# State copies behind the expert loop, expert weights in halves, and the last LayerNorm of the second tile partly on ScalarE

**Trace summary.** One profiled execution on the slowest core, in us unless ns is written; L12 is line 12 of the kernel. 1 busy time (PEld: TensorE's weight loads), 2 busy tenths in 40 slices (PEclk: granted clock), 3 DMA queues, 4 the chain that ended last, 5 costly groups with the idle time before them and its releaser, 6 DMA issues.

```text
span 1041.7 us, 12931 instructions
## 1 busy us (share of the span) xinstructions
PE 928.7 (89%) x5206; PEld 486.5 (47%) x5206; DVE 392.7 (38%) x620; ACT 181.3 (17%) x446; POOL 84.2 (8%) x88
## 2 busy tenths in 40 slices
PE   6599999898997999999779999999999999999993
PEld 4485677456885444674535333333333333333331
DVE  2038999696333332157442122112111212122115
ACT  2311222232212120010422011101110111011110
POOL 1202222120001213000020000000000000000000
PEclk9799999998998988699579999999999999999997
DMA  9996899787899999999989999999999999999992
GB/s 307 402 368 243 344 396 394 263 339 260 308 312 418 428 428 383 334 381 364 400 298 393 396 425 424 428 425 425 425 428 429 424 424 429 426 425 426 426 413 102
DMA packets 68793, 392.34 MB, mean 377 GB/s; under 512 B 4570, under 2 KB 11278, under 8 KB 47063
## 3 DMA queue, kind: packets, MB, share of 16 engines
q1 hardware_dynamic: 52160, 295.92, 71.4%
q0 software_dynamic: 9808, 84.03, 20.0%
q10 hardware_dynamic: 6784, 11.82, 3.2%
HBM read 386.03 MB, written 49.71 MB: 418 GB/s over the span
## 4 chain that ended last, share of the span: by engine, by line
PE 51%; DMA 34%; DVE 10%; issue 2%; ACT 1%; SPq 1%; ACTq 0%; DVEq 0%; POOLq 0%
DMA ring<-in_w_exp_up_dram 27%; PE bank L862 13%; PE bank L447 10%; DVE ring L1407 3%; DMA ring<-in_cache_v_pages_dram,pidx 3%; DVE S L1411 3%; PE bank L744 3%; PE bank L457 3%; PE bank L650 2%; DMA ring<-in_w_in_dram 2%; PE bank L880 2%; PE bank L720 2%; PE bank L889 1%; DMA ring<-in_cache_k_pages_dram,pidx 1%; PE bank L534 1%
## 5 line engine op out<-in xcount | busy, mean ns | idle before, releaser
L862 PE MATMUL bank<-ring,hT 128*64 128x512 f32 x1024 | 228.4, 598 | 15.9 <-DMA ring<-in_w_exp_up_dram 14.7
L862 PEld LDWEIGHTS bank<-ring,hT 128*64 128x64 f32 x1024 | 85.8, 137 | 156.7 <-issue 156.7
L447 PE MATMUL bank<-hT,ring 128*128 128x264 f32 x576 | 141.5, 404 | 3.1 <-DMA ring<-in_w_in_dram 3.1
L880 PE MATMUL bank<-ring,hT 128*64 128x512 f32 x512 | 118.6, 604 | 19.5 <-DVE hT L1816 19.5
L447 PEld LDWEIGHTS bank<-hT,ring 128*128 128x128 f32 x576 | 112.4, 199 | 25.2 <-issue 5.4
L1810 DVE TENSOR_TENSOR hT<-hT,bank 128x256 f32<-128x256 f32 x32 | 19.5, 610 | 215.1 <-ACT hT L1319 196.7
L1407 DVE TENSOR_TENSOR ring<-ring,qbc 128x4096 f32<-128x4096 f32 x16 | 70.8, 4428 | 43.0 <-ACTq L970 41.3
L962 ACT ACTIVATE work<-bank 128x512 f32<-128x512 f32 (+6 forms) x86 | 38.0, 451 | 279.2 <-PE bank L880 188.4
L880 PEld LDWEIGHTS bank<-ring,hT 128*64 128x64 f32 x512 | 40.9, 138 | 76.6 <-issue 76.6
L1411 DVE TENSOR_REDUCE S<-ring 128x64 f32<-128x4096 f32 x16 | 70.6, 4414 | 0.3
L889 PE MATMUL bank<-S,work 64*128 64x512 f32 x256 | 63.6, 615 | 1.5 <-ACT work L962 1.5
(11 more groups left out here) (368 smaller groups left out, 879.6 us busy)
## 6 DMA issues: line engine op xcount, KB each, us to landing
ring<-in_w_exp_up_dram SPq DMA_DIRECT2D x32, 2048.0 KB, 21.7
ring<-in_w_exp_down_dram SPq DMA_DIRECT2D x32, 2048.0 KB, 20.1
ring<-in_w_exp_gate_dram SPq DMA_DIRECT2D x32, 2048.0 KB, 17.2
ring<-in_w_ada_dram SPq DMA_DIRECT2D x12, 2048.0 KB, 13.2
out_dram<-in_state_dil_kv_dram SPq DMA_DIRECT2D x6, 4064.0 KB
ring<-in_w_in_dram SPq DMA_DIRECT2D x11, 2048.0 KB, 20.8
out_dram<-in_state_dil_kv_dram ACTq DMA_DIRECT2D x16, 508.0 KB, 7.6
out_dram<-in_state_dil_kv_dram SPq DMA_DIRECT2D x8, 992.0 KB
```

The lines of the kernel that those rows point to most:

```text
L447: i = mm(bk[:, 0:NT], w[:, k, j * P:(j + 1) * P], hT3[:, k, :], start=(k == 0), stop=(k == KC - 1))
L862: i = mm(side(2, half).rearrange("p (m n) -> p m n", m=2), xT[s][:, k, :], w[:, :, k, half * 256:(half + 1) * 256], start=(k == 0), stop=( ...
L880: i = mm(side(4, half), aT[:, a:a + SLOT], w[:, f, half * 512:(half + 1) * 512], start=(f == 0), stop=(f == FC - 1))
```

**Starting point.**

| | us |
|---|---|
| median of three runs | 1042.86 |
| profiled execution, its own time | 1043.49 |
| its span in the trace | 1041.7 |
| TensorE busy in the span | 928.7 (89%) |
| VectorE busy | 392.7 (38%) |
| ScalarE busy | 181.3 (17%) |
| gate-up matmuls (L862), busy | 228.4 |
| wait of those matmuls for `w_exp_up`, in all | 14.7 |
| down matmuls (L880), busy | 118.6 |

**Computes.**

```python
def _hier_moe(h, ...):
    ...                                     # top-1 group of 4, top-2 of its 8 experts
    yb = (silu(xb @ w_eg[e]) * (xb @ w_eu[e])) @ w_ed[e]     # for every expert e
    return sum of yb * row_w over the experts of each token

f  = _hier_moe(tok, ...)
xp = _layer_norm(ALPHA * xp + mod_p[5] * fp, ln2_g[l], ln2_b[l])     # 256 x 1024
xs = _layer_norm(ALPHA * xs + mod_s[5] * fs, ln2_g[l], ln2_b[l])     # 8 x 1024
kv_all = jnp.concatenate([buf, new_row], axis=1)
ds_l[g].append(kv_all[:, dseq:])            # updated window buffer, per sample
```

**Modification.** Four things. The copy of sample 6 leaves the loop's loads and goes behind them, after that of sample 7. Gate and up weights are loaded as two DMAs each, in the order gate first half, up first half, gate second half, up second half, with a semaphore for each half; gate-up waits for the second half only at its fifth of eight steps. The sample part of `combine` is done after the down products instead of before the transposes. For tile 1, ScalarE takes sums, squares and the scale and shift from PSUM, and VectorE is left with the small steps and with the multiplication by `lng` and addition of `lnb`. (Left out below: the line that names the four new semaphores.)

```diff
@@ -178,6 +178,7 @@
         first_pick = [v[:, t, DM:DM + 2 * SLOT] for t in range(3)]
         first_rows = [tokw[:, 0:512], tokat[:, 0:512]]
         warm = work[:, 2640:2641]
+        neg_mean = stat[:, 20:21]
         grow = [S[:, i * 512:(i + 1) * 512] for i in range(2)]
 
         bank = [ctx.enter_context(nc.psum_tensor(f"bank{i}", [P, 512], F32)) for i in range(8)]
@@ -231,6 +232,7 @@
         w_full = [sem(f"w_full{i}") for i in range(6)]
         k_full = [sem(f"k_full{i}") for i in range(3)]
         ew_full = [sem(f"ew_full{i}") for i in range(6)]
+        ew_half = [[sem(f"ew_half{s}{q}") for q in range(2)] for s in range(2)]
 
 
         turn, uses = {}, [0] * 8
@@ -854,10 +856,11 @@
             def gate_up(s, nth, load, first_two=False):
 
                 pe.wait_ge(s_xT, 2 if first_two else nth)
-                pe.wait_ge(ew_full[3 * s], load)
-                pe.wait_ge(ew_full[3 * s + 1], load)
+                pe.wait_ge(ew_half[s][0], 2 * load)
                 w = ring[:, 3 * s:3 * s + 2, :].rearrange("p m (k n) -> p m k n", k=KC)
                 for k in range(KC):
+                    if k == KC // 2:
+                        pe.wait_ge(ew_half[s][1], 2 * load)
                     for half in range(2):
                         i = mm(side(2, half).rearrange("p (m n) -> p m n", m=2), xT[s][:, k, :],
                                w[:, :, k, half * 256:(half + 1) * 256], start=(k == 0), stop=(k == KC - 1))
@@ -883,10 +886,18 @@
 
             def combine(s, stop=False):
 
+                combine_prompt(s, stop)
+                combine_sample(s, stop)
+
+            def combine_prompt(s, stop=False):
+
                 for t in range(2):
                     for half in range(2):
                         r = slice(half * SLOT, (half + 1) * SLOT)
                         mm(bank[5 * t + half][:, :], pick[s][r, t * P:(t + 1) * P], grow[s][r, :], start=False, stop=stop)
+
+            def combine_sample(s, stop=False):
+
                 for half in range(2):
                     for j in range(2):
                         r, o = slice(half * SLOT, (half + 1) * SLOT), 32 * (2 * half + j)
@@ -900,9 +911,10 @@
                 pe.wait_ge(s_yrow, n)
                 pe.wait_ge(s_grow, n)
                 pe.wait_ge(s_pick, n)
-                combine((u + 1) % 2)
+                combine_prompt((u + 1) % 2)
                 turn_acts(n)
                 down(u % 2, n, load)
+                combine_sample((u + 1) % 2)
 
             gate_up(0, 1, 16, first_two=True)
             spread_tokens()
@@ -1327,10 +1339,24 @@
             with act.Fori(1, n_r * (NE // UNR)) as i4:
                 for u in range(UNR):
                     expert(u, UNR * i4 + u + 1)
+            act.wait_ge(s_comb, act.snap(n_r * NE + 1))
+            for h in range(2):
+                A(x[:, 1, h * 512:(h + 1) * 512], bank[5 + h][:, :], ACT.Copy, scale=-1.0 / (32 * DM),
+                  accum_out=nst[:, 1, h:h + 1]).then_inc(s_parts, 1)
+            act.wait_ge(s_parts, 2)
+            A(neg_mean, nst[:, 1, 0:1], ACT.Identity, bias=nst[:, 1, 1:2]).then_inc(s_parts, 1)
+            act.wait_ge(s_parts, 3)
+            for h in range(2):
+                A(x[:, 1, h * 512:(h + 1) * 512], bank[5 + h][:, :], ACT.Square, bias=neg_mean, scale=1.0 / 32,
+                  accum_out=stat[:, 21 + h:22 + h]).then_inc(s_squares, 1)
             for n in (8, 9, 10):
                 act.wait_ge(s_var, n)
-                c = sdev[:, (0, 2, 1)[n - 8]:(0, 2, 1)[n - 8] + 1]
+                c = sdev[:, n - 8:n - 7]
                 A(c, c, ACT.Sqrt).then_inc(s_sd, 1)
+            act.wait_ge(s_scale1, 1)
+            for h in range(2):
+                A(x[:, 1, h * 512:(h + 1) * 512], bank[5 + h][:, :], ACT.Identity,
+                  bias=stat[:, 23:24], scale=sdev[:, 1:2]).then_inc(s_rows1, 1)
             for t, (t0, tn) in enumerate(TT[0:2]):
                 act.wait_ge(s_y, t + 1)
                 act.dma_start(y_prompt[0, t0:t0 + tn, :], x[0:tn, t, :]).then_inc(s_out, 16)
@@ -1881,7 +1907,7 @@
 
             def sample_rows():
 
-                dve.wait_ge(s_sd, 9)
+                dve.wait_ge(s_sd, 10)
                 link(V.reciprocal(sdev[:, 2:3], sdev[:, 2:3]))
                 link(V.scalar_tensor_tensor(m, m, mean_q, lngq, ALU.subtract, ALU.mult))
                 V.scalar_tensor_tensor(xq, m, sdev[:, 2:3], lnbq, ALU.mult, ALU.add).then_inc(s_yq, 1)
@@ -1905,11 +1931,17 @@
 
             sample_sums()
             tile_var(0)
+            dve.wait_ge(s_squares, 2)
+            V.scalar_tensor_tensor(sdev[:, 1:2], stat[:, 21:22], EPS, stat[:, 22:23], ALU.add, ALU.add).then_inc(s_var, 1)
             sample_var()
+            dve.wait_ge(s_sd, 9)
+            link(V.reciprocal(sdev[:, 1:2], sdev[:, 1:2]))
+            V.scalar_tensor_tensor(stat[:, 23:24], neg_mean, 32.0, sdev[:, 1:2], ALU.mult, ALU.mult).then_inc(s_scale1, 1)
             tile_rows(0, 8)
             sample_rows()
-            tile_var(1)
-            tile_rows(1, 10)
+            dve.wait_ge(s_rows1, 2)
+            link(V.tensor_tensor(x[:, 1, :], x[:, 1, :], lng, ALU.mult))
+            V.tensor_tensor(x[:, 1, :], x[:, 1, :], lnb, ALU.add).then_inc(s_y, 1)
 
 
         @block.gpsimd
@@ -2079,10 +2111,18 @@
             sp.wait_ge(s_vread[1], NB)
             load_w(("wo", 1))
 
+            def load_rows(s, m, e, q):
+
+                w = (w_eg, w_eu)[m]
+                src = w[0, bass.ds(e, 1)].rearrange("o (p k) n -> p (o k n)", k=KC)
+                sp.dma_start(ring[:, 3 * s + m, q * 2048:(q + 1) * 2048], src[:, q * 2048:(q + 1) * 2048]).then_inc(ew_half[s][q], 16)
+
             def load_expert(s, m, e):
                 w = (w_eg, w_eu, w_ed)[m]
                 if m < 2:
-                    dst, src = ring[:, 3 * s + m, :], w[0, bass.ds(e, 1)].rearrange("o (p k) n -> p (o k n)", k=KC)
+                    load_rows(s, m, e, 0)
+                    load_rows(s, m, e, 1)
+                    return
                 else:
                     dst = ring[:, 3 * s + m, :].rearrange("p (h n) -> p h n", h=2)
                     src = w[0, bass.ds(e, 1)].rearrange("o (h p j) n -> p (o h) (j n)", h=2, j=2)
@@ -2119,22 +2159,23 @@
             n_r = sp.value_load(rounds_i[0:1, 0:1], min_val=1, max_val=MAXR)
             for s in range(2):
                 sp.wait_ge(s_gu, s + 1)
-                load_expert(s, 0, 2 + s)
-                load_expert(s, 1, 2 + s)
+                for q in range(2):
+                    load_rows(s, 0, 2 + s, q)
+                    load_rows(s, 1, 2 + s, q)
                 sp.wait_ge(s_yt, s + 1)
                 load_expert(s, 2, 2 + s)
-                if s < 1:
-                    copy_state(2, NB - 2 + s, LATE_RUN)
             with sp.Fori(1, n_r * (NE // 2) - 1) as m2:
                 e = ((m2 + 1) % (NE // 2)) * 2
                 for s in range(2):
                     sp.wait_ge(s_gu, 2 * m2 + s + 1)
-                    load_expert(s, 0, e + s)
-                    load_expert(s, 1, e + s)
+                    for q in range(2):
+                        load_rows(s, 0, e + s, q)
+                        load_rows(s, 1, e + s, q)
                     sp.wait_ge(s_yt, 2 * m2 + s + 1)
                     load_expert(s, 2, e + s)
 
-            copy_state(2, NB - 1, LATE_RUN)
+            for g, b in ((2, NB - 1), (2, NB - 2)):
+                copy_state(g, b, LATE_RUN)
             sp.wait_ge(s_out, 2 * 16)
             sp.wait_ge(s_yout, 4 * 16)
 
```

More of the change, by code:

```diff
@@ L220, in trunk @@
         s_gu, s_sg, s_act, s_aTp, s_aT, s_yt, s_yrow, = (sem(n) for n in "s_gu s_sg s_act s_aTp s_aT s_yt s_yrow".split())
-        s_first, s_firstr, s_idx, s_pairs, s_pick, s_comb, s_spread, s_grow, s_alpha, s_q, s_yq, s_yout, = (sem(n) for n in "s_first s_firstr s_idx s_pairs s_pick s_comb s_spread s_grow s_alpha s_q s_yq s_yout".split())
+        s_first, s_firstr, s_idx, s_pairs, s_pick, s_comb, s_spread, s_grow, s_alpha, s_scale1, s_rows1, s_parts, s_squares, s_q, s_yq, s_yout, = (sem(n) for n in "s_first s_firstr s_idx s_pairs s_pick s_comb s_spread s_grow s_alpha s_scale1 s_rows1 s_parts s_squares s_q s_yq s_yout".split())
         s_y, s_out, s_st, s_stb, s_vout, = (sem(n) for n in "s_y s_out s_st s_stb s_vout".split())
```

**Outcome.** The kernel needs nearly the same time, 0.34% less.

The changed kernel takes 1039.84 us, the median of 20 runs (1035.83 to 1046.65), where the kernel before took 1043.31 us in 20 runs beside it. The ratio is 0.9966, 95% interval 0.9951 to 0.9982: 3.5 us faster, a quarter of the 14.6 us forecast, and outside the range of 1022 to 1036.

The account below looks back on a forecast made before the run. The prediction had DMA engines pacing the expert loop's end and TensorE its start, then the computation tail with copies just hidden. Its terms, 9 + 3.3 + 0.6 + 1.7 = 14.6 us, took 1042.9 to 1028.3 us, range 1022 to 1036.

Parts of the forecast that it names:

- The loop is bound by DMA at its end and by TensorE at its start: Expert loop: early experts every 13.96 us without wait; from 652.84 us loads at 14.77 us each cost 0.8 us more per expert.
- its own pace for some ten experts more: Expert loop: with one state copy gone from the queue, TensorE stays unhindered by loads for some ten more experts.
- The copy out of the loop, 9 us: Expert loop: one state copy (4064 KB, 9.8 us) leaves the queue before the late stretch; nearly all counted, 9 us won.
- that limit: Expert loop: slots limit how far loads run ahead, but the queue should be full again by the fifth expert.
- Two copies behind the loads take about 20 us and are just hidden: Behind the expert loads: two copies take about 20 us and end about when the tail does, costing nothing.
- The halves, 3.3 us: Last gate-up: it begins a half load early and ends up to 3.5 us sooner after the last load; 3.3 us counted.
- The rival named in the prediction: Expert loads: halves run less well, 15.4 us an expert instead of 14.77, costing 18 us, ending at 1046; slower given 0.03.
- The tail, 0.6 and 1.7 us: After the last gate-up: `combine_sample` in the wait for `grow` wins 0.6 us; ScalarE sharing LayerNorm beside VectorE wins 1.7 us.

**Why the prediction was wrong.**

The main cause of the small gain is that the DMA engines never ceased to be the limit: part of what the change freed on them went idle or was lost in rate, and the two long copies behind the loads outlasted the computation. After the change the DMA engines are busy until about 1033 us of a span of 1036.4, 4 us past VectorE's last instruction. From the first gate-up on, the change won 4.2 us in the trace (502.5 to 498.3); 14.6 had been forecast. Of the 10.4 us that are missing, 5.8 lie in the loop (12.3 forecast, 6.5 measured) and 4.6 behind the last gate-up, where 2.3 us were to be won and the stretch grew from 27.5 to 29.8 us.

Three terms were mis-sized. The halves, put at 3.3 us won, cost 2 to 4 us. The copies behind the loads, put at nothing, cost 3.2 us: with both left out the stretch behind the last gate-up took 26.6 us instead of 29.8. The copy moved out of the loop won 7.2 us there, not 9. A fourth was not in the sum: GpSimd's drain behind the sample rows' stores now ends last, 1.3 us. Step by step:

**The loop is bound by DMA at its end and by TensorE at its start.** Right. The wait of gate-up for `w_exp_up` fell from 14.7 to 7.9 us, and the forecast that one copy less gives TensorE its own pace for some ten experts more came about: its first such wait moved from 652.84 to 809.14 us.

**The copy out of the loop, 9 us.** Mis-sized. In the loop it won 7.2 us (with the copy put back alone the last gate-up ended 475.6 us after the first began, not 468.5; a second trace of the changed kernel had 470.1). About 3.9 us of the DMA time won went idle again: between 575 and 590 us both sets of weights were full and no load could be issued (none was between 564.0 and 579.4 us), a hole which the old copy had filled. I had named that limit and counted it as nearly nothing. Then the longer tail took 3.2 us back. Net 4.0 us, or 2.3 by the second trace.

**Two copies behind the loads take about 20 us and are just hidden.** Wrong: they end 4 us after VectorE. I priced the copies at the 426 GB/s of the loads. From DRAM to DRAM they ran at 316 to 344 GB/s, and two stores of 512 KB ran beside them: from the last weights at 1007.3 us to the last packet of a copy at 1033.4 it took 26 us. The trace of the kernel before had the price: behind its last loads the rate fell to 326 to 382 GB/s while the DMA share was 0.88 to 1.03, which gives 22 to 26 us for 8.3 MB. The stores of the rows, on ScalarE's queue, took 6.8 us to land instead of 2.7; without the copies they took 2.6. By the Trainium skill ("DMA: Bandwidth & Descriptors", section on queues, rings and completion order) each DMA engine goes round the queues that have work, packet by packet, so that a store on another queue shares the engine and does not wait for the whole backlog. The trace agrees as far as it goes: the first parts of the row stores landed at 1030.35 us, while the copies' last packet ended at 1033.43.

**The halves, 3.3 us.** Wrong in sign. Gate-up does start early: the last one's first half runs at 998.69 us, and it ends 3.65 us after its second half's weights are in, not 7.1. But the halves moved at 422 GB/s, in half as many packets again, where there were 426. An expert takes 14.91 us (988.01 to 1002.92) where it took 14.77, and over 27 experts that is about 4 us, all that the early start gives. With whole loads the last gate-up ended 469.0 and 468.2 us after the first began, with halves 468.5 and 470.1: no gain. Since the DMA engines also set the end, the later loads push the copies too. Behind the last gate-up it took 27.2 and 27.5 us with whole loads and 29.8 and 29.9 with halves, and the whole was 2 to 4 us longer with halves (498.3 and 500.0 against 496.3 and 495.7 us). The timed medians are split: one group of runs has the whole loads no faster (ratio to the kernel before 1.0006), the other 0.4% faster than the changed kernel beside them (0.9928 against 0.9973). The rival named in the prediction, that halves run less well, was right in kind; at 0.15 us an expert it was a quarter of the 0.6 us that this rival assumed. By the Trainium skill ("DMA: Bandwidth & Descriptors", section on bandwidth) DMAs of at least 1 MiB reach 75% of peak or more. The halves are just 1 MiB, and here, at a DMA share of 1.01, they gave 99% of the whole loads' rate; the missing 1% cost as much as the early start won.

**The tail, 0.6 and 1.7 us.** Right in size for VectorE, and worth nothing in time. From the last gate-up to VectorE's end it took 22.2 us instead of 24.4, late table load included (1.28 us at 1020.28). But VectorE didn't set the end. With the second tile's LayerNorm back on VectorE the time from the first gate-up on was 498.4 us instead of 498.3, and from the last gate-up on 28.9 instead of 29.8. Even without the copies only 0.9 us of the tail's 2.3 would have reached the end (26.6 us against 27.5). The forecast left out that moving tile 1's small steps ahead of the sample rows delays their stores (issued 20.1 us after the last gate-up, 19.1 with that LayerNorm put back), and with them GpSimd's drain: without the copies the drain ran for 5.0 us, to 1040.25, where the rows had landed at 1038.70 and the span ended at 1040.49.

What stays open: what sets the length of GpSimd's drain (5.0 us without the copies behind the loads, 8.2 with them) and whether storing the sample rows earlier would win the 1.3 us, which no run tried; and why one trace of the changed kernel was 1.7 us longer than the other from the first gate-up on.

**What to carry to other kernels.**

Where the DMA engines are full nearly to the end, moving a transfer only helps as far as it moves into DMA time that was idle. So add up bytes and rates up to the last store, price each kind of transfer at its own rate in the trace, look for a hole opening where it had been, and look at what each engine still does behind its last store. A gain in computation that ends before the last transfer is not a gain in time: ask which of the two ends last after all parts of the change, and not one part at a time. Here, splitting loads in a stretch bound by DMA traded a one-time early start against a rate loss on every load.

**What the runs showed of the hardware.**

A copy from DRAM to DRAM in packets of 4 KB ran at 316 to 344 GB/s with a DMA share of 1.01 to 1.03 (from 1010 to 1030 us, the row stores beside it at the end), where loads into SBUF in packets of 8 and 16 KB reached 422 to 426 at 1.01. The short packets aren't the whole of it: earlier in the same kernel, from 460 to 480 us, nearly all bytes are such copies in packets of 16 KB, at 364 GB/s and a share of 1.02. Halving gate and up loads from 2048 to 1024 KB cost 0.9% of the rate at a share of 1.01. GpSimd's last drain, begun as it issued its stores, ran for 5.0 us where no copy was behind the loads, and for 8.2 us beside the two copies.

Executions of one kernel scattered over 10 us (1035.83 to 1046.65), and the start of the first gate-up alone ranged from 538.1 to 546.7 us between traces. So 10 runs of a kernel once gave a ratio of 1.0006 and 6 runs of the same kernel 0.9928, where its two traces agreed within 0.6 us from there on.
